# Hybrid decoder layer on eight cores: the first stage's early keys in two small pieces per step, and the own tokens' norm picked by a 0/1 matrix

## The chip, the cores and the metric

The kernel runs on the 8 cores of one Trainium2 chip, as one program per core with no exchange between them. The metric is the device time of the slowest core in microseconds (us). Below, PE is TensorE, DVE is VectorE, ACT is ScalarE, POOL is GpSimd and SP is SyncE, whose queue issues nearly all loads.

## The reference, cut to what matters

```
mod = silu(c) @ w_ada + b_ada;  shift, scale, gate = split(mod, 3)      # c: (1, 2048), w_ada: (2048, 6144)
h = rms_norm(x, pre_norm) * (1 + scale) + shift                         # x: (512, 2048) float32
proj = h @ w_in                                                         # queries, keys, values, gates of three head groups
y = [short conv | forgetting attention | sparse attention] * silu(z)
x = x + gate * rms_norm(y @ w_out, post_norm)
```

Every core needs the keys and values of all 512 tokens, and queries only for its own 64 tokens (66 with the two that the convolution looks back to). Everything is float32.

## The kernel before, in words

Each core streams all weights from HBM once, 142.8 MB in 304 loads, in the fixed order `LOADS`. A load fills one of `NRAW` = 12 slots of `w_raw`; load number u waits until unit u - 12 has been consumed (`unit_used` for matrices that PE consumes, `ada_used` for those of DVE). SP issues the loads strictly in that order, so one that waits holds up all behind it.

**Exact products.** A product with float32 accuracy is made of three matmuls on rounded halves: hi times hi, lo times hi, hi times lo. ACT rounds a weight to `w_hi` (`hi_half`, 4 slots), DVE subtracts to get `w_lo` in place of the raw weight (`lo_half`). The activations have the same halves, `h_hi` and `h_lo`.

**The first stage** has 16 steps, one for each slice k of 128 of the 2048 input features. A step has

- four "ada" units of 512 KB: rows of `w_ada`, which DVE multiplies with silu(c) and sums (`ada_unit`), two for scale and two for shift of slice k. Only when all four are done can ACT make `h_hi[k]` (`h_rounded`) and the full `x_mix`, from which DVE makes `h_lo[k]` (`h_low`);
- one "first" unit of 448 KB: the weights of slice k for seven column tiles whose results stay in seven banks of PSUM for the whole stage. `first(k)` on PE makes three resident passes of 7 matmuls: hi by `h_hi`, lo by `h_hi`, and hi by `h_lo`;
- perhaps one "early" unit. Six more column tiles of keys (`kw` tile 1 and `kf` tiles 0 to 4; 16 slices each, 96 tile-slices) have only bank 7. A piece takes one tile over some slices whose `h` is there already, three matmuls for each slice, then DVE copies or adds the bank to SBUF (`early_sum`), and the next piece may use the bank. The table `EARLY` lists them as (step, tile, first slice, end): none in steps 0 to 2, one in each of steps 3 to 15 with 4, 5, 6, 7, 8, 8, 6, 6, 6, 6, 6, 7, 6 slices, and five pieces with 15 slices in a tail behind step 15, on banks that the resident tiles have freed.

Two places order the work. In `load_order` a step's loads stand as four ada units, first unit, early unit. In DVE's loop over the steps, with q the ada unit of step k just done: q = 0, `h_low(k - 1)`; q = 1, `lo_half` of the early unit of step k - 1; q = 2, the sum of the piece of step k - 2; behind q = 3, `lo_half` of the first unit of step k. ACT makes the `hi_half` of the first unit, `h_hi`, `x_mix`, then the `hi_half` of the early unit.

**The own tokens' norm.** The 66 own columns of x come transposed (`own_cols` into `xo_T`). ACT squares them in step 2, PE sums the squares over the 2048 features with 16 float32 matmuls by a matrix of ones behind `first(2)` (`own_sums`), ACT takes the root in step 3, and DVE takes the reciprocal and scales `xo_T` in step 5.

**Behind the first stage** PE works through panels of values, own-token products on raw weights (L729), the compression of keys (L740), attention, and the output product (L750), while DVE still has 28 ada units for the gate to do.

## Time and profile before

| | |
|---|---|
| median of 3 runs | 507.0 us (506.7 to 557.45) |
| the profiled execution | 506.41 us; span of its slowest core 504.6 us |
| spans of the 8 cores | 495.6 to 504.6 us, mean granted TensorE clock 0.983 to 0.987 |
| PE busy | 465.3 us, 92% |
| DVE busy | 294.1 us, 58% |
| ACT busy | 162.4 us, 32% |
| loads | 151.34 MB, mean 300 GB/s |

A busy share is the time in which the engine ran an instruction, over the span. PE and the loads are both near full over most of the span, so the share alone does not say which of them sets the time in a stage. One of the runs, at 557.45 us, is far from the other two and is not compared with.

### The profile page before, as it was taken

How to read it: one execution, taken by the hardware profiler on the slowest of the kernel's cores; microseconds unless marked ns; L12 is line 12 of the kernel's file. 1: busy time of each engine (PE TensorE's matmuls, PEld its weight loads, DVE VectorE, ACT ScalarE, POOL GpSimd, SP SyncE). 2: the span in 40 equal slices, each digit the busy share in tenths (PEclk: the TensorE clock that was granted, in tenths of full speed). 3: DMA queues.
4: the chain of work that ended last, by engine and by line, in shares of the span. 5: the costliest groups of instructions: out<-in, count | busy, mean ns of one | idle time of the engine just before them, and what ended most of it. 6: DMA issues, size and time to landing. Idle time of an engine off the chain costs nothing.

```text
span 504.6 us, 6080 instructions; the slowest of 8 cores (495.6 to 504.6 us)
## 1 busy us (share of the span) xinstructions
PE 465.3 (92%) x2296; PEld 310.8 (62%) x2296; DVE 294.1 (58%) x528; ACT 162.4 (32%) x269; POOL 1.4 (0%) x5
## 2 busy tenths in 40 slices
PE   1868979999999899899999999999999999999995
PEld 0556858788887776466555666666555575765341
DVE  2899887987998765113323388985747544231112
ACT  4663235454344421013121325553212321132212
POOL 0000000000000000000000000000000000000000
PEclk9988999999999999989999999999999999999998
DMA  7999997999999868999999999999999999997992
GB/s 217 326 330 327 320 331 243 319 315 296 317 323 322 280 199 189 295 341 337 301 342 337 300 270 330 324 323 337 308 325 328 322 313 319 334 327 221 205 399 104
DMA packets 47176, 151.34 MB, mean 300 GB/s; under 512 B 5493, under 2 KB 6533, under 8 KB 46636
## 3 DMA queue, kind: packets, MB, share of 16 engines
q1 hardware_dynamic: 46924, 150.68, 93.0%
q8 instruction: 18, 0.29, 0.3%
q10 hardware_dynamic: 192, 0.27, 0.1%
q14 instruction: 10, 0.08, 0.1%
q0 software_dynamic: 32, 0.01, 0.0%
HBM read 150.39 MB, written 0.55 MB: 299 GB/s over the span
## 4 chain that ended last, share of the span: by engine, by line
PE 69%; DMA 14%; DVE 10%; issue 3%; ACT 2%; SPq 1%; DVEq 0%
DMA w_raw<-stream 13%; PE bank L594 12%; PE bank L729 11%; PE bank L596 11%; PE bank L595 11%; PE bank L750 6%; DVE w_raw L1174 4%; DVE w_lo L1120 3%; PE bank L639 3%; PE bank L642 3%; PE bank L645 3%; PE bank L740 2%; DMA rel<-rel_bias 2%; PE bank L605 1%; PE bank L869 1%
## 5 line engine op out<-in xcount | busy, mean ns | idle before, releaser
L933 ACT ACTIVATE w_hi<-w_raw 128x512 fp32r<-128x512 f32 (+6 forms) x92 | 73.3, 797 | 207.2 <-DMA w_raw<-stream 188.9
L1120 DVE TENSOR_TENSOR w_lo<-w_raw,w_hi 128x512 fp32r<-128x512 f32 (+6 forms) x92 | 82.2, 899 | 80.8 <-ACT w_hi L933 80.3
L594 PE MATMUL bank<-w_hi,h_hi 128*128 128x512 f32 (+1 forms) x192 | 73.2, 381 | 3.5 <-DVE w_lo L1120 3.5
L596 PE MATMUL bank<-w_hi,h_lo 128*128 128x512 f32 (+1 forms) x192 | 68.8, 358 | 0.0
L595 PE MATMUL bank<-w_lo,h_hi 128*128 128x512 f32 (+1 forms) x192 | 68.7, 358 | 0.0
L729 PE MATMUL bank<-w_raw,xo_mix 128*64 128x512 f32 (+2 forms) x288 | 66.0, 561 | 0.0
L594 PEld LDWEIGHTS bank<-w_hi,h_hi 128*128 128x128 f32 x192 | 36.4, 189 | 29.7 <-issue 20.0
L594 PE MATMUL bank<-h_hi,w_hi 128*128 128x512 f32 x112 | 45.4, 405 | 5.0 <-DVE kw L1187 1.9
L596 PE MATMUL bank<-h_hi,w_lo 128*128 128x512 f32 x112 | 44.3, 396 | 0.0
L595 PE MATMUL bank<-h_lo,w_hi 128*128 128x512 f32 x112 | 44.2, 394 | 0.0
L596 PEld LDWEIGHTS bank<-w_hi,h_lo 128*128 128x128 f32 x192 | 36.4, 190 | 5.7
L595 PEld LDWEIGHTS bank<-w_lo,h_hi 128*128 128x128 f32 x192 | 36.5, 190 | 4.5 <-issue 0.2
L639 PE MATMUL bank<-h_hi,w_hi 128*128 128x512 f32 x112 | 30.8, 417 | 5.8 <-ACT h_hi L986 5.7
L750 PE MATMUL bank<-w_raw,zs 128*64 128x512 f32 x128 | 30.8, 602 | 0.0
L729 PEld LDWEIGHTS bank<-w_raw,xo_mix 128*64 128x64 f32 x288 | 17.1, 136 | 21.4 <-issue 17.6
L594 PEld LDWEIGHTS bank<-h_hi,w_hi 128*128 128x128 f32 x112 | 21.4, 191 | 14.0 <-issue 3.7
L1174 DVE CUSTOM_DVE_ANT_0 w_raw<-w_raw,c_bc,b 128x1024 f32<-128x1024 f32 x16 | 21.5, 1344 | 13.8 <-DMA w_raw<-stream 13.8
L645 PE MATMUL bank<-h_lo,w_hi 128*128 128x512 f32 x112 | 28.1, 390 | 1.5 <-DVE h_lo L1208 1.5
L642 PE MATMUL bank<-h_hi,w_lo 128*128 128x512 f32 x112 | 29.1, 400 | 0.0
L639 PEld LDWEIGHTS bank<-h_hi,w_hi 128*128 128x128 f32 x112 | 21.8, 198 | 11.7 <-issue 4.1
L1174 DVE CUSTOM_DVE_ANT_0 w_raw<-w_raw,c_bc,b_gate 128x1024 f32<-128x1024 f32 x16 | 21.4, 1339 | 8.2 <-DMA w_raw<-stream 8.2
L642 PEld LDWEIGHTS bank<-h_hi,w_lo 128*128 128x128 f32 x112 | 22.1, 197 | 5.0
(202 smaller groups left out, 550.8 us busy)
## 6 DMA issues: line engine op xcount, KB each, us to landing
w_raw<-stream SPq DMA_DIRECT2D x224, 512.0 KB, 9.5
w_raw<-stream SPq DMA_DIRECT2D x34, 256.0 KB, 9.5
w_raw<-stream SPq DMA_DIRECT2D x18, 448.0 KB, 9.2
x_sb<-x SPq DMA_DIRECT2D x4, 1024.0 KB, 11.9
w_raw<-stream SPq DMA_DIRECT2D x7, 384.0 KB, 6.0
w_raw<-stream SPq DMA_DIRECT2D x8, 274.0 KB, 7.5
w_raw<-stream SPq DMA_DIRECT2D x8, 262.0 KB, 8.4
bias_t<-t_rows SPq DMA_DIRECT2D x6, 128.0 KB, 4.8
```

The lines of the kernel that those rows point to most:

```text
L594: pe.matmul(dst, a_hi, b_hi, start=first, stop=False)
L595: pe.matmul(dst, a_hi, b_lo, start=False, stop=False)
L596: return pe.matmul(dst, a_lo, b_hi, start=False, stop=last)
L639: pe.matmul(bank[m][:, :], hi[:, cs[m]], h_hi[:, k, :], start=k == 0, stop=False)
L642: pe.matmul(bank[m][:, :], lo[:, cs[m]], h_hi[:, k, :], start=False, stop=False)
L645: mm = pe.matmul(bank[m][:, :], hi[:, cs[m]], h_lo[:, k, :], start=False, stop=k == KT - 1)
L729: mm = pe.matmul(dst[rows, 0:n], xo_mix[:, k, 0:OWN], raw(w)[:, ws], start=k < 2, stop=k >= KT - 2)
L740: mm = pe.matmul(bank[6 - a][rows, w1 * CMP_HID:(w1 + 1) * CMP_HID], tokens, raw(w)[:, cs], start=r < 2, stop=r >= CMP_STRIDE - 2)
L750: mm = pe.matmul(bank[half][n * OWN:(n + 1) * OWN, :], zs[:, m, :], raw(w)[:, n * S:(n + 1) * S], start=i == 0, stop=i == KT - 1)
L933: act.activation(split(w)[0], raw(w), ACT.Copy).then_inc(hi_done, 1)
L1120: dve.tensor_tensor(lo, raw(w), hi.bitcast(F32), ALU.subtract).then_inc(lo_done, 1)
L1174: dve.tensor_tensor_reduce(src, src, c_bc[:, half * HALF:(half + 1) * HALF], scale, mid[:, i:i + 1] if half else bias, ALU.mult, ALU.add, ...
```

## The change

**Early keys.** `plan_pieces` replaces the table by a rotation over the six tiles with pieces of at most 4 slices: one piece of 2 slices in step 1, and two pieces in each of steps 2 to 15. The slices in steps 1 to 15 are 2, 5, 7, 7, and then 6 in each; 9 are left for the five pieces of the tail (3, 2, 2, 1, 1). The two pieces of a step come in one load unit. The first of them (the front piece, listed in `FRONT`) runs between the resident passes of `first(k)`, behind the first pass; the other (the back piece) runs behind `first(k)`. A front piece takes only slices below k, a back piece may take slice k too. Both use bank 7, one after the other. With one sum for each piece, DVE has 29 sums ahead of the tail where it had 13, and 34 in all where it had 18.

**Order.** A step's loads now stand as three ada units, first unit, early unit, fourth ada unit. ACT makes both `hi_half` ahead of `h_hi`. DVE does the front sum of the last step at q = 1, and behind the step's fourth ada unit the back sum of the last step, `lo_half` of the early unit, `lo_half` of the first unit.

**Own norm.** The 512 tokens' own 1/rms values are in `rstd` already. A new input `own_sel`, a 0/1 matrix of 512 by 66 (132 KB), is loaded into `sel` behind x. DVE multiplies it with `rstd` before step 0, and `own_sums` becomes 4 matmuls by ones ahead of `first(0)`, which spread the picked values over all partitions; ACT copies them out in step 0. The square, the root and the reciprocal of the own columns are gone.

```diff
-EARLY = [(3, 0, 0, 4), (4, 1, 0, 5), (5, 2, 0, 6), (6, 3, 0, 7), (7, 4, 0, 8), (8, 5, 0, 8),
-         (9, 0, 4, 10), (10, 1, 5, 11), (11, 2, 6, 12), (12, 3, 7, 13), (13, 4, 8, 14), (14, 5, 8, 15), (15, 0, 10, 16),
-         (KT, 1, 11, 16), (KT, 2, 12, 16), (KT, 3, 13, 16), (KT, 4, 14, 16), (KT, 5, 15, 16)]
+def plan_pieces():
+
+    made, pieces = [0] * len(EARLY_TILES), []
+    turn = itertools.cycle(range(len(EARLY_TILES)))
+    for step in range(1, KT):
+        if step >= 2:
+            t = next(turn)
+            pieces.append((step, t, made[t], min(step, made[t] + PIECE_MOST)))
+            made[t] = pieces[-1][3]
+        t = next(turn)
+        pieces.append((step, t, made[t], min(step + 1, made[t] + PIECE_MOST)))
+        made[t] = pieces[-1][3]
+    rest = sorted((made[t], t) for t in range(len(EARLY_TILES)) if made[t] < KT)
+    return pieces + [(KT, t, k0, KT) for k0, t in rest]
+
+PIECE_MOST = 4
...
-        units += [("ada", (n, half), HALF) for half in range(2) for n in (KT + k, k)]
-        units += [("first", (k,), FIRST_W)] + early(k)
+        ada = [("ada", (n, half), HALF) for half in range(2) for n in (KT + k, k)]
+        units += ada[:3] + [("first", (k,), FIRST_W)] + early(k) + ada[3:]
...
             def own_sums():
 
-                pe.wait_ge(x_sq, ST + 1)
-                for k in range(KT):
-                    mm = pe.matmul(bank[7][:, 0:HALO], ones, xo_mix[:, k, :], start=k == 0, stop=k == KT - 1)
+                pe.wait_ge(own_picked, 1)
+                for s in range(ST):
+                    mm = pe.matmul(bank[7][:, 0:HALO], ones, sel[:, s, :], start=s == 0, stop=s == ST - 1)
...
                 for m in range(FIRST_W // P):
                     pe.matmul(bank[m][:, :], hi[:, cs[m]], h_hi[:, k, :], start=k == 0, stop=False)
+                for e in FRONT:
+                    if EARLY[e][0] == k:
+                        early(e)
                 pe.wait_ge(*lo_of(w))
...
             for k in range(KT):
-                hi_half(STEP_W[k][0])
+                for w in STEP_W[k]:
+                    hi_half(w)
                 act.wait_ge(ada_used, ADA_PER * (k + 1))
...
+            dve.wait_ge(sel_in, 16)
+            dve.tensor_tensor(sel[:, :, :], sel[:, :, :], rstd[:, :].rearrange("p (s n) -> p s n", n=1)
+                              .to_broadcast([P, ST, HALO]), ALU.mult).then_inc(own_picked, 1)
...
+            def step_halves(step):
+
+                back_sum(step - 1)
+                for w in STEP_W[step][1:] + STEP_W[step][:1]:
+                    lo_half(w)
...
                     if q == H_AT and k >= 1:
                         h_low(k - 1)
-                    if q == EARLY_LO_AT and k >= 1:
-                        for w in STEP_W[k - 1][1:]:
-                            lo_half(w)
-                    if q == FLUSH_AT and k >= 2:
-                        early_sums(k - 2)
-                lo_half(STEP_W[k][0])
+                    if q == FRONT_AT and k >= 1:
+                        front_sum(k - 1)
+                step_halves(k)
```

The order of DVE's instructions in one steady step of the first stage, before. The rows with `half_sc`, `half_sh`, `mod_sc` and `mod_sh` among the outputs are the four ada units (each has a short second row, which reads its sum out); `w_lo` is a low half, `h_lo` the low half of the activations, `kf_early` a sum.

```order
L1174 ISA w_raw,half_sc<-w_raw,c_bc,b_107,cols 128x1024 [waits raw_in9]
L1174 ISA half_sc 128x1
L1208 TENSOR_TENSOR h_lo<-x_mix,h_hi 128x512 [waits h_full]
L1174 ISA w_raw,half_sh<-w_raw,c_bc,cols 128x1024 [waits raw_in10]
L1174 ISA half_sh 128x1
L1120 TENSOR_TENSOR w_lo<-w_raw,w_hi 128x768 [waits hi_done]
L1174 ISA w_raw,mod_sc<-w_raw,c_bc,half_sc,cols 128x1024 [waits ada_used,raw_in11]
L1174 ISA mod_sc 128x1
L1187 COPY kf_early<-bank 128x512 [waits unit_used]
L1174 ISA w_raw,mod_sh<-w_raw,c_bc,half_sh 128x1024 [waits ada_used,raw_in0]
L1174 ISA mod_sh 128x1
L1120 TENSOR_TENSOR w_lo<-w_raw,w_hi 128x896 [waits hi_done]
```

And the same step after the change:

```order
L1211 ISA w_raw,half_sc<-w_raw,c_bc,b_108,cols 128x1024 [waits raw_in5]
L1211 ISA half_sc 128x1
L1261 TENSOR_TENSOR h_lo<-x_mix,h_hi 128x512 [waits h_full]
L1211 ISA w_raw,half_sh<-w_raw,c_bc,cols 128x1024 [waits raw_in6]
L1211 ISA half_sh 128x1
L1229 TENSOR_TENSOR kf_early<-bank,kf_early 128x512 [waits front_mm]
L1211 ISA w_raw,mod_sc<-w_raw,c_bc,half_sc,cols 128x1024 [waits ada_used,raw_in7]
L1211 ISA mod_sc 128x1
L1211 ISA w_raw,mod_sh<-w_raw,c_bc,half_sh 128x1024 [waits ada_used,raw_in10]
L1211 ISA mod_sh 128x1
L1229 TENSOR_TENSOR kf_early<-bank,kf_early 128x512 [waits unit_used]
L1154 TENSOR_TENSOR w_lo<-w_raw,w_hi 128x768 [waits hi_done]
```

(The `w_lo` of 896 columns follows as the next row.) There is one more sum in the step, and the two low halves stand behind it and behind the fourth ada unit.

SP's queue over two steady steps, before: four ada loads, then the first and the early unit.

```order
L553 DMA w_raw<-stream 128x1024 [waits ada_used] x4
L553 DMA w_raw<-stream 128x896 [waits unit_used]
L553 DMA w_raw<-stream 128x768 [waits unit_used]
L553 DMA w_raw<-stream 128x1024 [waits ada_used] x4
L553 DMA w_raw<-stream 128x896 [waits unit_used]
```

After, at the end of the stage, where the shift shows: the load of 896 and that of 768 columns stand ahead of the step's last ada load.

```order
L588 DMA w_raw<-stream 128x1024 [waits ada_used] x4
L588 DMA w_raw<-stream 128x896 [waits unit_used]
L588 DMA w_raw<-stream 128x768 [waits unit_used]
L588 DMA w_raw<-stream 128x1024 [waits ada_used]
L588 DMA w_raw<-stream 128x384 [waits ada_used]
```

Of each "x4" after the change, the first is the last ada load of one step and the other three are the first ones of the next.

## Rows read from the trace of the kernel before

**Rows 1.** The page: busy time and share of the span, instructions.

```profile
PE 465.3 (92%) x2296; PEld 310.8 (62%) x2296; DVE 294.1 (58%) x528; ACT 162.4 (32%) x269; POOL 1.4 (0%) x5
```

**Rows 2.** Engines by stretch of the span: busy us, granted clock, DMA share, GB/s.

```profile
core 2: us, PE busy (x) PEld busy (x) DVE busy (x) ACT busy (x) POOL busy (x), PEclk, DMA share, GB/s
75.00:80.00 5.00, 5.00 (x18) 3.97 (x17) 5.00 (x8) 1.61 (x3) 0.00 (x0) 0.71 0.60 209
180.00:185.00 5.00, 5.00 (x24) 4.14 (x23) 2.81 (x5) 1.94 (x5) 0.00 (x0) 1.00 0.47 144
200.00:250.00 50.00, 47.57 (x229) 28.06 (x226) 11.09 (x18) 6.72 (x10) 0.00 (x0) 0.97 1.00 315
```

**Rows 3.** PE in order of time, first stage; in brackets the idle time before.

```profile
33.13 3.00 PE L639 MATMUL bank<-h_hi,w_hi 128*128 128x512 f32 x7 [3.87 <-ACT h_hi L986]
...
46.59 2.89 PE L639 MATMUL bank<-h_hi,w_hi 128*128 128x512 f32 x7 [1.87 <-ACT h_hi L986]
...
53.10 3.68 PE L628 MATMUL bank<-xo_mix,cst 128*128 128x66 f32 x32
...
73.18 0.50 PE L594 MATMUL bank<-h_hi,w_hi 128*128 128x512 f32 x1 [1.92 <-DVE kw L1187]
```

**Rows 4.** The chain that ended last, in order of time: start, us, what.

```profile
31.00 13.86 DMA w_raw<-stream
...
45.83 0.71 ACT h_hi L986
...
53.67 11.90 DMA w_raw<-stream
...
126.79 1.59 PE bank L639 x7
...
174.16 1.59 PE bank L639 x7
```

**Rows 5.** DVE in order of time, one steady step: start, us.

```profile
115.94 0.69 DVE L1208 TENSOR_TENSOR h_lo<-x_mix,h_hi 128x512 fp32r<-128x512 f32 x1
116.55 1.28 DVE L1174 CUSTOM_DVE_ANT_0 w_raw<-w_raw,c_bc,cols 128x1024 f32<-128x1024 f32 x1
...
117.75 0.95 DVE L1120 TENSOR_TENSOR w_lo<-w_raw,w_hi 128x768 fp32r<-128x768 f32 x1
118.62 1.34 DVE L1174 CUSTOM_DVE_ANT_0 w_raw<-w_raw,c_bc,half_sc 128x1024 f32<-128x1024 f32 x1
```

**Rows 6.** DVE's groups by shape, 60 to 190 us: busy us, mean ns.

```profile
L1120 DVE TENSOR_TENSOR w_lo<-w_raw,w_hi 128x896 fp32r<-128x896 f32 x14 | 15.2, 1089 | 2.7 <-ACT w_hi L933 2.6
```

**Rows 7.** DVE in order of time in the tail of the stage.

```profile
183.04 0.69 DVE L1189 TENSOR_TENSOR kw<-bank,kw 128x512 f32<-128x512 f32 x1 [2.19 <-PE bank L596]
183.65 1.34 DVE L1174 CUSTOM_DVE_ANT_0 w_raw<-w_raw,c_bc,b_gate 128x1024 f32<-128x1024 f32 x1
...
186.41 0.69 DVE L1120 TENSOR_TENSOR w_lo<-w_raw,w_hi 128x512 fp32r<-128x512 f32 x1
187.01 0.69 DVE L1189 TENSOR_TENSOR kf_early<-bank,kf_early 128x512 f32<-128x512 f32 x1
```

**Rows 8.** PE: the first matmul of the next stage, and its wait at 213.78.

```profile
195.77 0.47 PE L594 MATMUL bank<-w_hi,h_hi 128*128 128x512 f32 x1 [0.80 <-DVE w_lo L1120]
...
213.78 0.50 PE L594 MATMUL bank<-w_hi,h_hi 128*128 128x512 f32 x1 [2.14 <-DVE w_lo L1120]
```

**Rows 9.** Load issues: count, KB each, median us from issue to landing.

```profile
w_raw<-stream SPq DMA_DIRECT2D x224, 512.0 KB, 9.5
...
w_raw<-stream SPq DMA_DIRECT2D x7, 384.0 KB, 6.0
```

**Rows 10.** What SP's queue waited for, 60 to 200 us: total, times, longest.

```profile
SPq L553 <- PE bank L596: 63.7, 15, 6.9
```

**Rows 11.** Core 3 of the same execution: its span and mean granted clock.

```profile
core 3: 495.6 us, clock 0.985
```

**Rows 12.** Core 3, own-token matmuls: duration ns min/median/max, first and last start.

```profile
L729 PE MATMUL bank<-w_raw,xo_mix x288: 379/592/644, 194.9 to 434.6; 128*64 128x512 f32 x112, 128*64 128x274 f32 x16, 128*64 128x256 f32 x16
```

More of the change, by code:

```diff
@@ L18 @@
 from contextlib import ExitStack
+import itertools
 import numpy as np
@@ L163, in early @@
     def early(step):
-        return [("early", (e,), (k1 - k0) * P) for e, (at, _, k0, k1) in enumerate(EARLY) if at == step]
+        return [("early", (u,), sum(EARLY[e][3] - EARLY[e][2] for e in pieces) * P)
+                for u, pieces in enumerate(EARLY_UNITS) if EARLY[pieces[0]][0] == step]
     def gate(a, b):
@@ L249 @@
 S_OF = {w: s for s, w in enumerate(SPLIT_W)}
+LO_ORDER = [w for ws in STEP_W for w in ws[1:] + ws[:1]]
+LO_ORDER += SPLIT_W[len(LO_ORDER):]
 ISSUE = {w: [] for w in range(N_FIRST - 1, NW)}
```

109 lines of the change are left out of this document (63 added, 46 removed).

## The prediction

> **What bounds the kernel now.** I read the busy shares first, then the stretches, then the chain of waits, then PE's and DVE's rows in the first stage. PE is busy for 465.3 us of 504.6 [rows 1], so at most some 39 us of PE's idle time can be had in the whole kernel, and only what lies in the first stage is touched. From 200 us on PE is busy for 47.6 us of 50 while the loads are at share 1.00 [rows 2]: two resources run level there, and an earlier start of that part carries through only if the loads come earlier too.
>
> The first stage ends where PE starts the first panel, at 195.77 us [rows 8]. Early in it PE starves: 3.87 us before step 0, 1.87 before step 2, 1.92 before the piece of step 4 [rows 3], and behind such waits the clock is granted at 0.71 on average from 75 to 80 us [rows 2], a part of it spent at 1.2 GHz. Step 2 also carries the own sums, 3.68 us on PE [rows 3]. Later PE is behind: it has too much early work in steps 6 to 8 and 15 slices in the tail, while the loads wait for it. SP waited 63.7 us for the last matmul of an early piece, a wait hidden as long as loads are queued [rows 10]; where it is not, the loads fall to share 0.60 (75 to 80 us) and 0.47 (180 to 185 us) [rows 2].
>
> Does an earlier first stage shorten the whole? Core 3 starts its own-token matmuls at 194.9 us and spans 495.6 us [rows 11, 12]; the slowest core starts its first panel at 195.77, its own tokens about 3 us later, and spans 504.6. A core that is nearly 4 us ahead there ends 9 us ahead. That is no proof, but it speaks for a shift at full size.
>
> **The change, part by part.**
>
> *PE's work per slice is the same.* Seven resident matmuls take 1.59 us start to start at full clock [rows 4], 0.227 each. A step has 21, an early slice 3 more (0.68 us). A step with 6 slices is 39 matmuls, 8.85 us. What moves is where the slices are: up to step 4, 21 slices where there were 9; in the tail 9 where there were 15.
>
> *Own sums.* The 16 matmuls (3.5 us to the next start) leave step 2; four, by the same row 0.9 us, go ahead of step 0 into PE's wait of 3.87 us [rows 3]. The cost is a DVE product over 264 elements ahead of the ada units of step 0, some 0.4 us (its nearest row is the 512-element pass, 0.61 us start to start [rows 5]), and 135 KB of load, 0.4 us. Step 0 starts 0.4 us later. In step 2 the gain is nothing by itself, since the next start there waits for loads, but it makes room for 5 slices.
>
> *When steps can start.* The chain gives two landings: 44.86 us, the first unit of step 2, and 65.57 us, the first ada unit of step 5 [rows 4]. Between them lie 6.77 MB, so unhindered loads run at 327 GB/s. After the change a step starts when its fourth ada unit has landed and DVE (1.34 [rows 5]) and ACT (0.71 and a signal [rows 4]) are through, 2.1 us later. For step 2 that landing is 44.86 plus 7 slices (0.46 MB), the own columns (0.54 MB, now ahead of it) and the matrix: 1.14 MB, 3.5 us; so it starts at 50.4 us, where it was 46.59, and PE waits some 4 us. With a half clock as before (its 21 matmuls took 6.5 us [rows 3]) and 5 slices it ends at 60.3. Steps 3 and 4 have 7 slices, 9.55 us each, and their loads (step 4: 65.57 us less one ada unit, plus 12 slices and the matrix, 66.8 us) are there in time. So PE reaches step 5 at 79.5 us with 21 slices done.
>
> *The pace of steps 5 to 15.* Four limits lie close together. PE: 8.85 us. Loads: 2.95 MB at 327 GB/s, 9.0 us; at the 315 GB/s of 200 to 250 us [rows 2], 9.4. DVE: from the end of PE's back piece to the next but one start it does, start to start, sum 0.61, low halves 0.87 and 1.00 (1.09 less the overlap of 0.09 [rows 6]), ada 1.27 (1.34 less its overlap), `h_lo` 0.61, ada 1.20, front sum 0.61, ada 1.27, ada 1.20 [rows 5, 7], 8.65 us, and ACT 0.75 and 0.15 of signals make 9.55. This chain spans two steps less one PE step, so twice the pace is at least 8.85 + 9.55 = 18.4: 9.2 us. The ring of loads: the early load of step k + 2 waits for the back piece of step k, and the fourth ada load now stands behind it. A 384 KB load takes 6.0 us from issue to landing [rows 9], an ada unit 1.6 more, the start 2.1: 9.7, and twice the pace is 18.55, 9.3 us. I take 9.25. Only the first two existed before; the sixteen more sums (one more a step, 0.61 us each) are what makes DVE's a limit. The own norm still costs DVE a product in step 5, now close to a limit: 0.5 us.
>
> For the length of a load the Trainium skill has another price ("DMA: Bandwidth & Descriptors", section "Anatomy of one DMA"): a fixed part of about 2 us and the bytes at 436 GB/s, given for loads issued from GpSimd, which would be an estimate of 2.9 us for 384 KB. By it the ring would be no limit and the pace 9.2; the rows' 6.0 us includes loads queued ahead, as it will here. By the one the time is 0.5 us lower than by the other.
>
> Step 15 so starts at 79.5 + 92.5 + 0.5 = 172.5 us (before: 174.16 [rows 4]) and PE ends it at 181.35, where it was just before 183.04, when DVE takes the sum [rows 7].
>
> *The tail.* PE has 9 slices, 6.1 us, but DVE's list sets the end: before, from 183.04 us to PE's first panel matmul at 195.77 [rows 7, 8], 12.7 us, with 15 slices (10.2 us) on PE. After: the sum 0.61; two ada units 2.55; low half of 256 columns 0.35; sum 0.61; ada, low half, sum 2.25; ada, low half of 128, sum 2.1; then 0.2, 0.61, and the panel's low half 0.61 [durations as in rows 5 and 7], 9.9 us, with signals 10.3. The first panel matmul is at 191.65 us: 4.1 us earlier.
>
> *Behind it.* PE waits 2.14 us at 213.78 us for a panel [rows 8] whose load stood in the queue behind those of the tail. SP gets through these loads when the tail's pieces are consumed, some 2.7 to 4.6 us earlier, so I keep the wait and carry the 4.1 us through. From 506.41 us, the profiled execution's own time, that gives 502.3; it lies 0.6 below the median, so **503.0 us**, a ratio of 0.992. A measurement of this kernel can tell about 2% from no change.
>
> **The rivals.**
>
> *A: the gain is eaten by a longer step.* All four limits within 0.5 us of each other rarely overlap perfectly. With signals and a late ada unit the pace is 9.6 us: step 15 starts 3.5 us later, and of 4.1 us some 0.6 are left, 506.5 us. For it: DVE would be busy for 8.6 of 9.25 us, and its order puts two sums that wait for PE ahead of ada units that free slots; five steps before the change, 126.79 to 174.16 us [rows 4], took 9.5 us each, one of them with 7 slices. The same result comes if the later stages wait for loads instead. Against: PE was behind in those five steps, and the smaller pieces let it wait less for bank 7.
>
> *B: the ring of loads starves (slower).* The place is SP's queue in steps 5 to 15: a late back piece holds the early load, and with it the fourth ada unit, without which no step starts. It decides from an issue-to-landing time of 6.75 us, where the pace is 9.65 and the gain is gone. At 7.5 us the pace is 10.0 and the time 7.8 us longer than forecast, 511 us; at the 9.5 us of the 512 KB loads [rows 9] it is 11.0 and 520 us. For it: that median, and the share of 0.60 where a piece was late [rows 2]. Against: the 9.5 us are mostly loads queued ahead of it, which a later issue doesn't wait for twice.
>
> *C: PE's pace (faster).* If the loads keep 327 GB/s and DVE's chain overlaps, the pace is 8.95 to 9.0, 3 us less: 500 us. If the wait at 213.78 us and the slow clock behind it go as well, 4 us more, 496 us. For it: the shares of 0.60 and 0.47 [rows 2] are loading time that could come back. Against: DVE's chain of 9.55 us has no slack for it.
>
> *D: it doesn't do what it says.* The slices may be moved and PE still starve for loads as before, since bytes are the same: then only the tail is shorter, by 2.4 us, 504.5 us. That lies inside the forecast's range.
>
> **How the numbers follow.** Forecast with D (500.8 to 505): 0.45. A (505 to 508.5): 0.24. B (above 508.5): 0.13, of it 0.04 above 517. C (below 500.8): 0.18, of it 0.08 below 497. The range reaches from 498.0, which leaves 0.1 of C out, to 509.5, which leaves out most of B. Faster by over 2% (below 496.9): 0.08; slower by over 2% (above 517.1): 0.04; within: 0.88. Nothing but C with both its parts reaches the 10 us that 2% are.
>
> **What the profile after would show.** Step 2's first resident matmul at 50.4 us, behind a wait of 4 us; no stretch with a clock of 0.71 from 75 to 80; first(15) at 172.5 us; steps 9.25 us apart; PE idle up to 0.4 us before each step, released by ACT's `h_hi`; DVE busy over 90% from 80 to 170 us; the first panel at 191.7 us. If the steps are 9.6 us apart or more, it is A where DVE is busy at the release, and B where DVE waits for loads ahead of the fourth ada unit. What would make me wrong beyond that: loads slower than 315 GB/s because eight cores no longer pause, or a shift that the later stages don't keep.

## The result, and the profile after

| | before | after |
|---|---|---|
| median, same chip | 507.28 us (12 runs) | 507.57 us (12 runs) |
| ratio after to before | | 1.0038, 95% interval 1.0023 to 1.0054 |
| the profiled execution | 506.41 us, span 504.6 | 508.52 us, span 506.7 |
| first panel matmul, slowest core | 195.77 us | 197.28 us |

The change costs 0.4%, some 2 us, where the forecast had a gain of 0.8%. It is a small loss, but its interval lies wholly above 1. (Some executions ran slower, with a lower granted clock on one die or both; every ratio leaves them out, so it need not be the ratio of the two medians.)

The page says little by itself. It answers to [rows 1]: PE has the same work, DVE has 9 us more, about what the sixteen new sums take.

```profile
PE 464.1 (92%) x2272; PEld 306.1 (60%) x2272; DVE 303.4 (60%) x546; ACT 163.6 (32%) x270; POOL 1.4 (0%) x5
```

The stretches of the slowest core after, core 3, against [rows 2]; the columns are the same.

```profile
core 3: us, PE busy (x) PEld busy (x) DVE busy (x) ACT busy (x) POOL busy (x), PEclk, DMA share, GB/s
50.00:55.00 5.00, 4.38 (x12) 3.47 (x13) 5.00 (x7) 2.00 (x3) 0.00 (x0) 0.66 0.99 338
75.00:80.00 5.00, 5.00 (x23) 4.13 (x22) 4.96 (x8) 1.80 (x2) 0.00 (x0) 1.00 1.02 357
90.00:170.00 80.00, 76.56 (x328) 60.29 (x326) 72.70 (x108) 37.74 (x64) 0.00 (x0) 1.00 0.98 308
...
190.00:195.00 5.00, 4.80 (x13) 3.24 (x14) 4.50 (x10) 0.70 (x2) 0.00 (x0) 0.66 1.00 310
```

What the change was to do, it did: between 75 and 80 us the clock is 1.00 where it was 0.71, and the loads' share is 1.02 where it was 0.60. But from 90 to 170 us PE is busy for 76.56 us of 80. Before, the same stretch of its slowest core read

```profile
90.00:170.00 80.00, 78.21 (x341) 63.20 (x340) 69.47 (x101) 34.93 (x57) 0.00 (x0) 1.00 0.99 314
```

so PE does less in the steady steps than before, with loads that bring 308 GB/s instead of 314. The share of 0.98 beside 308 GB/s does not say that the loads are at their limit: in e4 and e5 below, a share of 0.99 goes with up to 328 and 326 GB/s.

PE in order of time, after, to be held against [rows 3] and [rows 8]. L674 is the first matmul of a step; in brackets the idle time before it.

```profile
50.62 3.19 PE L674 MATMUL bank<-h_hi,w_hi 128*128 128x512 f32 x7 [4.13 <-ACT h_hi L1024]
60.53 1.75 PE L674 MATMUL bank<-h_hi,w_hi 128*128 128x512 f32 x7
70.92 1.88 PE L674 MATMUL bank<-h_hi,w_hi 128*128 128x512 f32 x7 [0.17 <-ACT h_hi L1024]
81.82 0.50 PE L674 MATMUL bank<-h_hi,w_hi 128*128 128x512 f32 x1 [0.97 <-ACT h_hi L1024]
...
119.88 1.88 PE L674 MATMUL bank<-h_hi,w_hi 128*128 128x512 f32 x7 [0.40 <-ACT h_hi L1024]
121.59 0.39 PE L629 MATMUL bank<-h_hi,w_hi 128*128 128x512 f32 x1
...
128.62 0.39 PE L631 MATMUL bank<-h_hi,w_lo 128*128 128x512 f32 x1
129.31 1.89 PE L674 MATMUL bank<-h_hi,w_hi 128*128 128x512 f32 x7 [0.30 <-ACT h_hi L1024]
...
177.03 1.89 PE L674 MATMUL bank<-h_hi,w_hi 128*128 128x512 f32 x7 [0.29 <-ACT h_hi L1024]
...
190.16 0.47 PE L629 MATMUL bank<-h_hi,w_hi 128*128 128x512 f32 x1 [1.93 <-DVE w_lo L1154]
197.28 0.47 PE L629 MATMUL bank<-w_hi,h_hi 128*128 128x512 f32 x1 [0.44 <-DVE w_lo L1154]
...
215.69 0.50 PE L629 MATMUL bank<-w_hi,h_hi 128*128 128x512 f32 x1 [1.00 <-DVE w_lo L1154]
```

Step 2 starts at 50.62 us and step 3 at 60.53, as forecast (50.4 and 60.3). Step 5, forecast for 79.5, starts 2.3 us late. From step 5 to step 15 it is 95.2 us, 9.52 a step. Before, from 126.79 to 174.16 us [rows 4], it was 9.47. Over steps 5 to 14 PE had 66 slices before and has 60 now, 4 us less work, for the same time. In 12 of the 16 steps PE now waits for `h_hi`, mostly 0.3 to 0.97 us.

DVE in the same steady step, against [rows 5]. The first row is the back sum, which waits for PE; the second is both low halves; L1211 with 1.3 us is an ada unit, the last one of the step at 127.12.

```profile
119.51 0.69 DVE L1229 TENSOR_TENSOR kf_early<-bank,kf_early 128x512 f32<-128x512 f32 x1 [0.54 <-PE bank L631]
120.12 1.95 DVE L1154 TENSOR_TENSOR w_lo<-w_raw,w_hi 128x768 fp32r<-128x768 f32 x2
...
127.12 1.28 DVE L1211 CUSTOM_DVE_ANT_0 w_raw<-w_raw,c_bc,half_sh 128x1024 f32<-128x1024 f32 x1
129.05 0.69 DVE L1229 TENSOR_TENSOR kf_early<-bank,kf_early 128x512 f32<-128x512 f32 x1 [0.64 <-PE bank L631]
```

This is a loop over two engines, with two arms. DVE's arm: the end of PE's step k - 1 (the last matmul of a back piece starts at 119.09 us and takes 0.39) releases the back sum, behind which DVE works through its list, with no idle time over 0.2 us, up to the fourth ada unit, which through ACT releases PE's step k + 1 at 129.31. That is 9.83 us. PE's arm: its step from 119.88 to the end of its back piece at 129.01, 9.13 us. The loop spans two steps, so twice the pace is the sum of the two arms, 18.96.

From 129.01 us on, the chain of waits of the same core doesn't go over DVE's list, but over a load. The load of an early unit waits for the end of PE's back piece, and the load of the fourth ada unit stands right behind it in SP's queue. It was issued at 129.41 us and landed at 136.68; DVE waited for it, and PE's step started at 138.91. The last three rows show the same hand-over a little later, where SP's instruction at 148.09 stands right behind PE's last matmul:

```profile
129.41 7.27 DMA w_raw<-stream
...
136.71 1.28 DVE w_raw L1211
...
138.91 1.89 PE bank L674 x7
...
147.84 0.24 PE bank L631
...
148.09 0.33 SPq L588
...
148.47 7.53 DMA w_raw<-stream
```

This second loop is the prediction's ring of loads. It has the same arm on PE, and an arm over the loads of 9.9 us (129.01 to 138.91). So two loops of nearly the same length take turns: half of 9.13 and 9.83 is 9.48, half of 9.13 and 9.9 is 9.51. The view that tells them apart in every experiment below is what DVE waited for, here from 80 to 180 us of the kernel after (total us, times, longest):

```profile
DVE kf_early L1229 <- PE bank L631: 4.1, 6, 1.4
DVE kw L1229 <- PE bank L631: 2.1, 3, 0.9
DVE w_raw L1211 <- DMA w_raw<-stream: 2.0, 5, 0.6
```

Nine waits for PE's back piece, and five for an ada unit that hadn't landed.

### The profile page after: what moved, and what is told of

It is laid out like the page before. It is cut to its first block, busy times and chain, and to the rows that moved or that the text cites. A ratio compares the mean times of both kernels' runs of the same rounds, so it can differ in the third digit from the quotient of the medians.

```text
span 506.7 us, 6074 instructions; the slowest of 8 cores (497.2 to 506.7 us)
## 1 busy us (share of the span) xinstructions
PE 464.1 (92%) x2272; PEld 306.1 (60%) x2272; DVE 303.4 (60%) x546; ACT 163.6 (32%) x270; POOL 1.4 (0%) x5
## 4 chain that ended last, share of the span: by engine, by line
PE 67%; DMA 14%; DVE 12%; ACT 3%; issue 2%; SPq 1%; DVEq 0%; ACTq 0%
DMA w_raw<-stream 12%; PE bank L629 11%; PE bank L770 11%; PE bank L631 10%; PE bank L630 10%; PE bank L791 6%; DVE w_raw L1211 6%; DVE w_lo L1154 4%; PE bank L674 3%; PE bank L680 3%; PE bank L683 3%; PE bank L781 2%; DMA rel<-rel_bias 2%; ACT h_hi L1024 1%; PE bank L640 1%
## 5 line engine op out<-in xcount | busy, mean ns | idle before, releaser
L974 ACT ACTIVATE w_hi<-w_raw 128x512 fp32r<-128x512 f32 (+7 forms) x94 | 73.4, 787 | 186.0 <-DMA w_raw<-stream 172.9
L1154 DVE TENSOR_TENSOR w_lo<-w_raw,w_hi 128x896 fp32r<-128x896 f32 (+5 forms) x94 | 81.2, 881 | 79.4 <-ACT w_hi L974 79.1
L629 PE MATMUL bank<-h_hi,w_hi 128*128 128x512 f32 x112 | 45.4, 406 | 2.5 <-DVE w_lo L1154 2.4
L674 PE MATMUL bank<-h_hi,w_hi 128*128 128x512 f32 x112 | 32.5, 433 | 11.1 <-ACT h_hi L1024 11.0
L674 PEld LDWEIGHTS bank<-h_hi,w_hi 128*128 128x128 f32 x112 | 21.4, 201 | 20.8 <-ACT h_hi L1024 16.6
L1211 DVE CUSTOM_DVE_ANT_0 w_raw<-w_raw,c_bc,b_gate 128x1024 f32<-128x1024 f32 x16 | 21.4, 1339 | 10.7 <-DMA w_raw<-stream 10.6
L631 PEld LDWEIGHTS bank<-h_hi,w_lo 128*128 128x128 f32 x112 | 21.4, 191 | 4.7
L680 PEld LDWEIGHTS bank<-h_hi,w_lo 128*128 128x128 f32 x112 | 21.5, 192 | 4.6
```

What stands on the lines that cost most here:

```text
L629: pe.matmul(dst, a_hi, b_hi, start=first, stop=False)
L631: return pe.matmul(dst, a_lo, b_hi, start=False, stop=last)
L674: pe.matmul(bank[m][:, :], hi[:, cs[m]], h_hi[:, k, :], start=k == 0, stop=False)
L680: pe.matmul(bank[m][:, :], lo[:, cs[m]], h_hi[:, k, :], start=False, stop=False)
L974: act.activation(split(w)[0], raw(w), ACT.Copy).then_inc(hi_done, 1)
L1154: dve.tensor_tensor(lo, raw(w), hi.bitcast(F32), ALU.subtract).then_inc(lo_done, 1)
```

## The experiments

To compare the paces I took from each trace, on all eight cores, the end of ACT's `h_hi` of step 5 and of step 15. The table has their means and a tenth of their distance. Kernels measured together ran on one chip, beside runs of the kernel before there; chips differ by about 1%, so times are compared by their ratios. The paces are not corrected for this. Before and e12 are alike up to step 15 and read 9.48 and 9.35; e5 and e11 are alike up to there and read 9.01 and 9.05. A difference of 0.15 us between two rows of different chips therefore shows nothing by itself.

| kernel | step 5 | step 15 | pace | median (ratio to before) |
|---|---|---|---|---|
| before | 74.8 | 169.5 | 9.48 | 507.28 |
| after | 80.8 | 175.9 | 9.51 | 507.57 (1.0038) |
| e1 loads in old order | 78.5 | 172.4 | 9.40 | 503.55 (1.0021) |
| e2 e1, ACT in old order | 81.0 | 185.3 | 10.43 | 516.51 (1.0272) |
| e3 before with new norm | 73.5 | 166.6 | 9.31 | 502.53 (0.9999) |
| e4 after, two products | 77.5 | 167.7 | 9.02 | 498.62, one run |
| e5 e1, sums moved | 78.7 | 168.8 | 9.01 | 500.95 (0.992) |
| e6 after, sums moved | 79.7 | 173.3 | 9.37 | 506.65 (1.0018) |
| e7 e1, short sums | 80.1 | 169.8 | 8.97 | 499.99, one run |
| e8 after, 11 slots | 83.0 | 182.9 | 9.99 | 520.50, one run |
| e9 e5, late loads spread | 77.2 | 170.6 | 9.34 | 501.03 (0.9984) |
| e10 before, late loads spread | 73.6 | 170.0 | 9.64 | 503.50 (1.0039) |
| e11 e5, late row earlier | 78.5 | 169.0 | 9.05 | 499.45 (0.9871) |
| e12 before, late row earlier | 74.8 | 168.3 | 9.35 | (0.9978) |

The median of before on the chip of e1 to e4 was 502.50 us, on that of e5 to e8 506.31, of e9 and e10 502.13, of e11 and e12 506.52.

**e1: the loads in the order of before.**

```diff
-        units += ada[:3] + [("first", (k,), FIRST_W)] + early(k) + ada[3:]
+        units += ada + [("first", (k,), FIRST_W)] + early(k)
```

> The changed kernel with one edit undone: a step's loads stand as four ada units, first unit, early unit again; everything else stays. After the change a step starts 9.95 us after the back piece two steps before (its early load must be issued, land, then the fourth ada unit behind it, then DVE and ACT). Theory R (this ring of loads sets the pace): here only the early load and ACT's two passes stand between, 5.4 + 1.5 = 6.9 us, so the pace falls from 9.5 to the next limit, 9.2 (DVE) or less, step 15 ends 3 us earlier, ratio 0.99. Theory L (the loads' own rate, 310 GB/s in this stage, sets it; 2.95 MB a step are 9.5 us whatever the order): pace unchanged within 0.1 us, ratio within 0.3% of the changed kernel. Theory D (DVE's chain with the additional sums): unchanged too.

Measured: ratio 1.0021 (1.0005 to 1.0037), pace 9.40, the same on each of the eight cores within 0.01, where the kernel after has 9.39 to 9.68. The 9.2 and the ratio of 0.99 of theory R did not come: the ring is gone, but little or nothing is gained, as this interval and that of the kernel after overlap. DVE's waits from 80 to 180 us, slowest core:

```profile
DVE kf_early L1229 <- PE bank L631: 6.3, 8, 1.3
DVE kw L1229 <- PE bank L631: 2.2, 3, 0.8
```

None for a load any more, eleven for PE's back piece. One turn on this core, from back sum to back sum. PE's steps start at 117.80 and 127.05 us, and its back pieces end at 117.40 and 126.93, so DVE's arm is 9.65, PE's 9.13, and half of their sum 9.39, the measured pace:

```profile
117.44 0.69 DVE L1229 TENSOR_TENSOR kf_early<-bank,kf_early 128x512 f32<-128x512 f32 x1 [0.55 <-PE bank L631]
...
126.97 0.69 DVE L1229 TENSOR_TENSOR kf_early<-bank,kf_early 128x512 f32<-128x512 f32 x1 [0.82 <-PE bank L631]
```

In the stretch from 90 to 170 us this core's loads moved 313 GB/s at a share of 0.97, so loads at some 313 GB/s were a rival for these 9.40 us. The next experiments take it away.

**e2: e1, and ACT's `hi_half` of the early unit behind `h_hi` and `x_mix`, as before.**

```diff
-                for w in STEP_W[k]:
-                    hi_half(w)
+                hi_half(STEP_W[k][0])
                 act.wait_ge(ada_used, ADA_PER * (k + 1))
...
+                for w in STEP_W[k][1:]:
+                    hi_half(w)
```

> As the run before, and ACT rounds the early unit behind h_hi again, as it did before the change, so that a step can start when its first unit has landed, without its early unit. Theory R: a little better than the run before, 0.4 MB or 1.2 us more slack for each start; pace 9.2 or less. Theory L: the pace of the steps is unchanged at 9.5, only each start lies some 1 us earlier, once: ratio 0.998 to the changed kernel. Theory D: unchanged or worse.

Measured: ratio 1.0272 (1.0258 to 1.0285), pace 10.43. DVE on the slowest core, 120 to 131 us:

```profile
123.08 0.69 DVE L1230 TENSOR_TENSOR kf_early<-bank,kf_early 128x512 f32<-128x512 f32 x1 [0.58 <-PE bank L631]
124.83 1.96 DVE L1155 TENSOR_TENSOR w_lo<-w_raw,w_hi 128x768 fp32r<-128x768 f32 x2 [1.05 <-ACT w_hi L974]
```

The expectation of a pace of 9.2, or of 9.5 with earlier starts, was missed. A wait of 1.05 us came into the list behind the back sum, and PE now waits in the step too (0.64 us for the low half of the early unit, in each step). Both arms grew: DVE's from the end of one back piece, 123.05 us, to PE's start at 133.84 is 10.8, PE's from 123.41 to 133.45 is 10.0, and half of their sum is the 10.4 measured. The same `hi_half` is dear here because DVE's low halves, which wait for it, stand in the loop. With the loads in this order, the change's order on ACT was thus needed for its order on DVE.

**e3: the kernel before with the new norm alone**: the matrix, the four matmuls ahead of `first(0)` and the copy, in place of the square, the 16 matmuls, the root and the reciprocal.

```diff
-                for k in range(KT):
-                    mm = pe.matmul(bank[7][:, 0:HALO], ones, xo_mix[:, k, :], start=k == 0, stop=k == KT - 1)
+                for s in range(ST):
+                    mm = pe.matmul(bank[7][:, 0:HALO], ones, sel[:, s, :], start=s == 0, stop=s == ST - 1)
```

> The kernel before with the own norm alone taken from the change (0/1 matrix, four matmuls ahead of step 0), the early pieces and all orders as before. If the own sums' 3.5 us of PE in step 2 were on the path, as PE is behind from step 5 on, the stage ends up to 3 us earlier and the ratio is 0.994 to 0.996. If the loads set the pace there as well, it is 1.000.

Measured: ratio 0.9999 (0.9985 to 1.0013). By itself the norm is worth nothing on the whole time. That PE's 3.7 us in step 2 had been hidden by loads, as the forecast said, fits this; no run shows it apart. The pace of 9.31 has no row of the kernel before from the same chip beside it.

**e4: after, the early pieces of steps 1 to 15 without their hi-by-`h_lo` product.**

```diff
-                    mm = exact(bank[n][:, :], hi[:, cs], lo[:, cs], h_hi[:, k, :], h_lo[:, k, :],
-                               k == k0, k == k1 - 1)
+                    if e < NE - N_TAIL:
+                        pe.matmul(bank[n][:, :], hi[:, cs], h_hi[:, k, :], start=k == k0, stop=False)
+                        mm = pe.matmul(bank[n][:, :], lo[:, cs], h_hi[:, k, :], start=False, stop=k == k1 - 1)
```

> The changed kernel, the early pieces of steps 1 to 15 without their hi-by-low product of the weights' low... that is, with two matmuls for a slice instead of three (the product of h_lo is left out). PE's work of a step falls from 8.85 to 7.5 us. Theory P (PE's 9.0 to 9.2 us a step sets the pace): the pace falls below 9.0. Theory L: it stays at 9.5 and PE is idle 1.7 us more a step. Theory R: the back piece ends 1.4 us earlier, so the ring is quicker by 1.4 us for each two steps: pace 8.8.

Measured: 498.62 us in one run, where before had a median of 502.50; pace 9.02, just above the 9.0 and 8.8 of theories P and R, and far from the 9.5 of theory L. A step of PE has 1.37 us less work, and the pace is 0.49 below that of the kernel after, on another chip. That fits PE's step as one arm of a loop (half of 1.37 is 0.68) and not as the whole of it. The loads can do a step in 9.02 us with their order of the kernel after: the 308 GB/s there were not their limit.

**e5: e1, and DVE's sum of the back piece behind the low halves.**

```diff
-                back_sum(step - 1)
                 for w in STEP_W[step][1:] + STEP_W[step][:1]:
                     lo_half(w)
+                back_sum(step - 1)
```

> The kernel after, with the loads of a step in the order of before (four ada units, first unit, early unit), as in e1, and with one move on VectorE: the sum of a back piece now stands behind the two low halves of the next step, not ahead of them. Theory (VectorE's chain sets the 9.40 us steps of e1): in e1 the sum waits for TensorE's last early matmul of the step before, and the low halves, two ada units, h_low, the front sum and two more ada units follow it, so twice the pace is 9.19 us of TensorE and about 9.6 of VectorE. With the sum moved, the sum's wait no longer holds up the halves, nothing in the chain waits for the end of TensorE's step, VectorE is merely busy for some 8.8 us a step, and TensorE's own 8.85 us with its signals of 0.2 to 0.35 set the pace: 9.05 to 9.2 a step, step 15 starts 2.2 to 3.5 us earlier than in e1, and the median is 2 to 3.5 us below e1's, ratio to before 0.994 to 0.998. Rival (loads set the pace, at some 315 GB/s when eight cores draw evenly): the pace stays at 9.4 whatever VectorE does, and the fourth ada unit, which lay 6 us ready in e1, lands just ahead of its use; ratio 1.002 as e1.

Measured: 500.95 us, ratio 0.992 (0.9892 to 0.9948), pace 9.01: it beats both kernels, by a little more than I had expected. Slowest core, the stretch from 90 to 170 us, and PE's starts there:

```profile
90.00:170.00 80.00, 79.84 (x349) 64.90 (x348) 77.26 (x116) 38.11 (x65) 0.00 (x0) 1.00 1.00 327
```

```profile
108.13 1.75 PE L674 MATMUL bank<-h_hi,w_hi 128*128 128x512 f32 x7
116.97 1.75 PE L674 MATMUL bank<-h_hi,w_hi 128*128 128x512 f32 x7
...
135.00 1.91 PE L674 MATMUL bank<-h_hi,w_hi 128*128 128x512 f32 x7 [0.16 <-ACT h_hi L1024]
```

Steps are 8.84 us apart, the 39 matmuls of 0.227 us and nothing else, until a load is late (ACT waits 0.95 us for one before 133.40 us). DVE is busier than in the kernel after (77.26 us of 80, against 72.70), and still is not the limit: its one instruction that waited for PE has moved to where PE is done, and from 80 to 170 us it never waits for PE. The loads move 327 GB/s, so the rival of e1, loads at 313 GB/s as the limit, is refuted.

**e6: the same move on DVE in the kernel after, load order kept.**

> The kernel after, its load order kept (three ada, first, early, fourth ada), with the same one move on VectorE: the sum of the back piece behind the two low halves. This tells the ring of loads from VectorE's chain in the kernel after. Ring theory: the early load of step k + 2 is issued when the back piece of step k ends, the fourth ada unit behind it is used 1.3 us after its landing, the start follows 9.94 us after the issue, and twice the pace is 9.94 + 9.19 = 19.1 us; VectorE's order changes nothing in it, so the pace stays 9.5 to 9.55 and the time within 0.5 us of after, ratio to before about 1.003. Rival (VectorE's chain sets the pace in after too): the pace falls by 0.3 us or more, the time by 3 us, ratio 0.997.

Measured: ratio 1.0018 (0.9996 to 1.004), pace 9.37. DVE's waits, 80 to 180 us, slowest core:

```profile
DVE w_raw L1211 <- DMA w_raw<-stream: 8.4, 10, 1.6
```

DVE's loop is gone and the ring alone is left: ten waits for a load, none for PE. The pace is 0.14 below that of the kernel after, no more than before and e12 differ by with the same steps; the rival's fall of 0.3 did not come. On one chip, e5 and e6 differ in the load order alone and are 1% apart, some 5 us.

The kernel after, e1, e6 and e5 together give the main result. The kernel after has a ratio of 1.0038. With the old load order alone (e1) it is 1.0021 and with the move on DVE alone (e6) 1.0018, and both intervals overlap that of the kernel after; with both together (e5) it is 0.992. One loop hides what the other costs.

**e7: e1 with sums on 64 of 512 columns ahead of the tail.**

```diff
-                    dve.tensor_tensor(dst, bank[early_bank(e)][:, :], dst, ALU.add).then_inc(early_out, 1)
+                    c = S if e >= NE - N_TAIL else 64
+                    dve.tensor_tensor(dst[:, 0:c], bank[early_bank(e)][:, 0:c], dst[:, 0:c], ALU.add).then_inc(early_out, 1)
```

> As e1 (loads in the order of before, all else as after), with every sum ahead of the tail made on 64 of its 512 columns, so that each of the two sums a step lasts some 0.2 us in place of 0.69: the kept keys are not right, and nothing else is changed. VectorE's order and its waits stay. Theory (VectorE's chain): the chain from the end of the back piece to the next but one start is 0.9 us shorter, twice the pace falls from 18.8 to 17.9 us, below twice TensorE's own, so the pace is 9.0 to 9.1, step 15 starts 3 to 4 us earlier than in e1 and the time is some 3.5 us below e1's. Rival (loads or TensorE set e1's pace): unchanged, 9.4.

The sums of the other 448 columns are left out. Measured: 499.99 us in one run, pace 8.97. Two sums of 0.22 us in place of 0.69 give the same as e5's move: 0.9 us out of DVE's list takes 0.43 off the pace of e1, about the half that a loop over two steps gives. Where PE's end stands at the head of the list, the length of the list counts; where it does not, as in e5, a full list of the same length does no harm.

**e8: the kernel after with 11 slots.**

```diff
-NRAW, NSPLIT = 12, 4
+NRAW, NSPLIT = 11, 4
```

> The kernel after with 11 slots of raw weights in place of 12. Unit u then waits for unit u - 11, so that the load of the first unit of step k + 2, and not only that of the early unit behind it, waits for the back piece of step k, and the fourth ada unit lands one load of 448 KB, about 1.4 us, later than with 12 slots. Ring theory: from the end of the back piece to the next but one start it is 9.94 + 1.4 = 11.3 us, twice the pace is 20.5, the pace 10.25 in place of 9.55, step 15 starts some 7 us later and the time is about 514 us. Rival (VectorE's chain of some 9.6 us sets the pace, the ring has slack): a slack of 0.2 to 0.4 us would be used up first, and the cost is at most half of that, or nothing if the loads lie ready as in e1.

Measured: 520.50 us in one run, pace 9.99 where the ring theory had 10.25 and the rival at most 9.9. DVE's waits on the slowest core, 80 to 180 us:

```profile
DVE w_raw L1211 <- DMA w_raw<-stream: 8.9, 6, 2.8
DVE kf_early L1229 <- PE bank L631: 5.1, 4, 2.1
```

The waits for loads are four times what they were. The direction is the ring's. The size does not decide: it is under the ring's price and 0.1 us above the rival's most, and the single run's cores lie between 9.72 and 10.32. The time is 6 us worse than I expected, since a ring of 11 also costs in the steps up to 5 (83.0 against 80.8) and behind the stage, which I had left out.

**e9: e5, and the nine small late loads spread over steps 8 to 10.** Some 12 to 20 us behind the start of the first panel, PE had a wait on the slowest core of every kernel so far. SP's queue in e5, slowest core:

```profile
187.80 0.43 SPq L598 DMA_DIRECT2D bf<-b_forget  x1
...
189.26 4.95 SPq L604 DMA_DIRECT2D bias_t<-t_rows  x6
194.26 5.93 SPq L588 DMA_DIRECT2D w_raw<-stream  x8
```

SP issues nine small loads in a row, 6.5 us, before the next weight load. e9 puts them ahead of the first unit's load in steps 8, 9 and 10:

```diff
-                if u == LATE_AFTER:
+                if u + 1 == WEIGHTS[FIRST_AT[LATE_STEP]]:
...
+                for part in range(2):
+                    if u + 1 == WEIGHTS[FIRST_AT[LATE_STEP + 1 + part]]:
```

> The kernel of e5, with the nine small loads that SyncE issued in one row behind the first stage (forget bias, two compression matrices, six rows of position biases) spread over steps 8, 9 and 10 of the first stage, three each, just ahead of the load of the step's first unit, where SyncE waits for TensorE anyway. In e5 the weight load behind that row had its slot free at 186.2 us and was issued at 192.7; the loads then paused and TensorE waited for a panel near 206 us. The bytes are the same. Theory (the row of issues is what starves TensorE behind the stage, and the loads set the pace from there on): the 3 to 4 us without loads come back, TensorE's wait near 206 us goes, and the time falls by 3 to 4 us, ratio to before 0.984 to 0.986. Rival 1 (from 200 us on TensorE itself is as late as the loads): the wait goes but returns as smaller ones, gain below 1 us, 0.990 to 0.992. Rival 2 (in the first stage SyncE has no spare time): each step with three small loads is up to 2 us longer, 0.994 to 1.0.

Measured: ratio 0.9984 (0.9968 to 1.0), worse than e5. PE of the slowest core, 85 to 140 us, only its steps with waits:

```profile
108.87 2.69 PE L677 MATMUL bank<-h_hi,w_hi 128*128 128x512 f32 x7 [3.50 <-ACT h_hi L1027]
...
130.43 1.88 PE L677 MATMUL bank<-h_hi,w_hi 128*128 128x512 f32 x7 [1.44 <-ACT h_hi L1027]
```

These are steps 8 and 10. From 200 to 250 us the same core's PE is busy for 50.00 us of 50: the wait behind the stage did go, but steps 8 to 10 lost more. My second rival was right in its range, though by another way than spare time of SP. The chain of the wait at 108.87 goes over the load of the step's early unit, which SP issued at once when its slot came free:

```profile
96.05 11.20 DMA w_raw<-stream
```

It took 11.2 us to land, where the median of the 384 KB loads in e5 is 6.5. In e5 the loads are full in the first stage, and by the 327 GB/s there 1 MB more is an estimated 3 us of loading.

**e10: the same move in the kernel before.**

> The kernel before with the same move of the nine small loads and nothing else. Its TensorE waited 2.14 us at 213.78 us on the slowest core. Theory (the row of issues makes that wait): the wait goes, and with it the slow clock behind it, 2 to 4 us, ratio 0.992 to 0.996. If this gain is the same size as that from e5 to e9, the move and the change of the first stage are independent, which also says that a shift of the first stage's end carries through. Rival (TensorE is behind the loads there, since the tail of before has 15 slices): 0.998 to 1.000.

Measured: ratio 1.0039 (1.0018 to 1.006), outside both expectations. Here the wait behind the stage went as well and the steps cost more than it (pace 9.64, though on another chip than the 9.48 of before). It agrees with e9 and not with what I had written for it.

**e11: e5, and the row of small loads six units earlier**, where SP waits for PE and the loads are not full any more.

```diff
-LATE_AFTER = WEIGHTS[N_FIRST] + 6
+LATE_AFTER = WEIGHTS[N_FIRST]
```

> The kernel of e5, with the row of nine small loads six units earlier in SyncE's queue, behind the first panel's load in place of behind the third panel's. e9 showed that these loads (1 MB) cost about 4.3 us in the middle of the first stage, where the loads are full, while TensorE's wait behind the stage did go. At the new place SyncE waits anyway (in e5 the next slot comes free at 175.6 us, the panel load was issued at 170.5) and the loads stand at share 0.74 between 170 and 200 us. Theory (the price of the row is where it stands): the first stage is as in e5, the load whose slot is free at 186.2 us is issued then and not at 192.7, TensorE's wait near 206 us goes, and the time is 2.4 to 3.3 us below e5's, ratio to before 0.985 to 0.988. Rival (the loads, not the issues, are what is late there: the 1 MB takes its 3 us wherever it stands): within 1 us of e5, 0.990 to 0.994.

Measured: 499.45 us, ratio 0.9871 (0.9835 to 0.9908), as the theory had it, and the lowest ratio here. Its interval still overlaps that of e5, so the trace has to carry the rest. SP's queue and the stretches of the slowest core:

```profile
172.19 0.47 SPq L598 DMA_DIRECT2D bf<-b_forget  x1
...
178.25 21.27 SPq L588 DMA_DIRECT2D w_raw<-stream  x15
```

```profile
170.00:200.00 30.00, 26.44 (x107) 18.34 (x109) 20.63 (x33) 7.69 (x17) 0.00 (x0) 0.94 0.96 261
200.00:250.00 50.00, 50.00 (x254) 29.06 (x250) 12.68 (x21) 8.97 (x14) 0.00 (x0) 1.00 1.00 327
```

The loads' share from 170 to 200 us is 0.96 where e5 had 0.74, and PE has no wait from 200 to 250 us on any core. The pace is as in e5. As means of the eight cores, the first panel starts at 189.3 us in e5 and 189.4 in e11, and from there to the end it is 305.9 and 304.6 us. So the same 1 MB of loads costs some 3 us in the steps (e9), 1.3 us in a row behind the stage (up to 3.3 us of waiting on a single core), and nothing here.

**e12: the same in the kernel before.**

> The kernel before with the row of nine small loads six units earlier in SyncE's queue and nothing else. In its trace the load behind the row had its slot free at 192.1 us and was issued at 198.0. Theory: the 2.14 us wait at 213.78 us of the slowest core goes, other cores have less of it, so 1 to 2.5 us, ratio 0.995 to 0.998. Rival 1 (another 3 us of small loads at 182 us hold up the panel's loads, which the tail of 15 slices leaves time for): nothing, 1.000. If e11 gains as much against e5, an earlier end of the first stage and this row are two separate matters, and the shift carried through.

Measured: ratio 0.9978 (0.9954 to 1.0003), as expected but with an interval that reaches to nothing. PE is busy for 50.00 us of 50 from 200 us on its slowest core too. From the first panel to the end the mean of the eight cores is 304.3 us where before has 305.7, the same gain of 1.3 to 1.4 us as from e5 to e11. So this row of loads is a matter by itself, and of one size in both kernels; by their times alone neither gain is clear of noise.

## Why the prediction was wrong

The forecast was 503.0 us and a gain. The sign was missed: 507.57, slower by 0.4%. The time lies in the band that I gave rival A (a longer step eats the gain), at a chance of 0.24. By the steps of the sum, with the slowest core's rows, the first panel came 5.6 us later than forecast. Step 15 even started 2.9 us later than before (177.03 against 174.16), and the shorter tail gave back only 1.4 of it, which is why the sign turned:

- **Step 2 and the work per slice: right.** 50.4 forecast, 50.62 measured, the slow clock behind the wait as well (0.66 from 50 to 55 us), step 3 at 60.53 against 60.3.
- **PE reaches step 5 at 79.5: 2.3 us too early.** Step 3 took 10.39 us and step 4 10.90, where 7 slices are 9.55. In both PE waited (0.17 and 0.97 us in front of steps 4 and 5), and step 3 lost 0.29 us to a low half. I had checked that their loads land in time. The loop over DVE, which I priced from step 5 on only, already runs here. The next rows are DVE's: a back sum that waits for PE, and then work with hardly a pause up to the fourth ada unit, which releases step 5 at 81.82.

```profile
70.79 0.69 DVE L1227 COPY kf_early<-bank 128x512 f32<-128x512 f32 x1 [0.77 <-PE bank L631]
...
74.66 1.25 DVE L1272 TENSOR_TENSOR xo_T<-xo_T,own_rstd 128x1056 f32<-128x1056 f32 x1
...
79.62 1.28 DVE L1211 CUSTOM_DVE_ANT_0 w_raw<-w_raw,c_bc,half_sh 128x1024 f32<-128x1024 f32 x1
```

  The own columns' product (1.17 us from its start to the next) stands in this list. I had set 0.5 us aside for it in the steps behind; it was spent here, in front of step 5.
- **The pace of 9.25: the step that failed.** Measured 9.52 on this core: 2.7 us over the ten steps, or 2.2 beyond the 0.5 us that I had set aside. The mechanism was named, both loops stood in the prediction, and the experiments find both: take one away and the other holds (e1 9.40, e6 9.37), take both and the pace is 9.01 (e5). What failed is the size of each term, PE's arm most of all. PE's arm was 8.85 and measured 9.13: behind a wait the first seven matmuls take 1.71 us from start to start, not 1.59, and the last matmul of a piece takes 0.39 to its end, not its pitch of 0.23, where a sum waits for it. DVE's list with ACT and signals was 9.55, measured 9.65 in e1, where no load is late. The ring was 9.7, measured 9.9 (from 129.01 us to PE's start at 138.91). Half of each sum gives 9.4 and 9.5, against my 9.2 and 9.3.
- **And the choice between them.** With two loops 0.1 us apart I took a value between the two. The pace is at least that of the longer one. By my own terms that meant 9.3 and up, and 9.3 up to 9.6 was nearly all of what rival A had.
- **The tail: 0.9 us short.** From the end of step 15 (186.1 us) to the panel 11.2 us, forecast 10.3, before 12.7. PE waited 1.93 us in front of 190.16 and then ran at a clock of 0.66 from 190 to 195 us. In DVE's list, the sum at 192.57 us waited 0.36 us for PE. The rest is small and not traced to one cause.
- **Behind the stage: right.** The first panel is 1.5 us later than before and the span 2.1 us longer. As means of the eight cores, from the first panel to the end of the span it is 305.7 us before, 306.1 after and 305.9 in e5, whose first panel is 4.9 us earlier than before: the shift carries through. That e5 has the ratio of 0.992 that I had forecast for the change is a coincidence, since it gets there with a pace of 9.01 and not of 9.25. I kept the wait behind the tail at its size; it is 1.00 us at 215.69 with waits of 1.02 and 0.58 us ahead of it, and e11 shows what it was.
- **The own norm's sums on PE: nothing**, as forecast, by e3. Its product on DVE is the one above.

Rival B had the ring decide only from an issue-to-landing time of 6.75 us. The 384 KB loads took 5.9 us here, where [rows 9] had 6.0, so that point was not reached. Yet at 5.9 the ring was one of the two binding loops already, since what stands beside this load in the loop was longer than I had it: PE's arm 9.13 us instead of 8.85, and the rest of the ring's arm 4.0 instead of 3.7. In the issues of the kernel after, on its page:

```profile
w_raw<-stream SPq DMA_DIRECT2D x11, 384.0 KB, 5.9
```

The Trainium skill ("DMA: Bandwidth & Descriptors", section "Anatomy of one DMA") has, for a load issued from GpSimd, about 2 us and the bytes at 436 GB/s. For 384 KB that gives an estimate of 2.9 us. The trace doesn't agree for these loads, which SP issues behind others in a full queue: 5.9 us. With an estimate of 2.9 us the ring would have had some 3 us of slack, which e6 and e8 exclude.

Rival C, PE's pace of 8.95 to 9.0, is what e5 nearly has: its condition was that DVE's chain overlaps, and that took a move of one instruction and the loads in their old order. Its time of 500 us, a ratio of 0.986, was not reached by that; e11 comes to 0.9871 with the row of small loads moved too. The move on DVE was in reach of the rows ahead: the order of DVE showed the back sum at the head of the list, and the low halves behind it had no need of it.

What stays open: whether a ring alone (e6, 9.37) is shorter than two loops that take turns (after, 9.51). The two ran on different chips, and the difference is no larger than that between two traces of the same steps.

## What to carry to other kernels

Where an instruction on a busy helper engine waits for the end of the main engine's step, everything behind it in the list becomes part of a loop, and the loop's time is the two arms divided by the steps that it spans: put the instruction that waits last and the ones that release the next step first. Of several loops near each other take at least the longest, never a mean, and count an arm to the end of its last instruction. Where two loops are nearly equal, an experiment that removes one of them shows little; remove both before you judge either. It also matters where small loads stand in a queue: here 1 MB of them cost from nothing to some 3 us, by how full the loads were at that place.

## What the hardware showed that I had not expected

- The busy share of the DMA engines doesn't tell whether loads can be faster: from 90 to 170 us it was 0.98 at 308 GB/s (after), 0.97 at 313 (e1) and 1.00 at 327 (e5), and on two cores of the kernel after 0.99 at 305 and 0.97 at 310.
- A matmul of 128 by 512 that follows others starts 0.227 us behind them, but is 0.39 us long to its end, and 0.47 to 0.50 behind a wait. A back sum of DVE started 0.03 us behind that end (119.48 and 119.51 us), not behind the 0.227: a hand-over from PE to DVE costs the difference.
- Eight cores at a busy share of PE of nearly 1.00 together (79 to 80 us of 80 on every core in e5, from 90 to 170 us) ran at a granted clock of 1.00 in that stretch.
